# A two-layer hybrid decoder step on one core: order of ScalarE's gate passes, the two mLSTM gate tickets as one, and the order at the start of the page stage

**Trace summary.** The page is one execution under the profiler, slowest core; times in us unless marked ns, Lnnn a source line. Parts: engine busy times, 40 slices in busy tenths (PEclk is TensorE's granted clock), DMA queues, the critical chain, the costliest instruction groups (busy, mean ns, idle before and its releaser), DMA issues.

```text
span 1714.0 us, 25548 instructions
## 1 busy us (share of the span) xinstructions
PE 1630.7 (95%) x9152; PEld 1330.9 (78%) x9152; DVE 760.4 (44%) x1438; ACT 331.5 (19%) x896; POOL 211.5 (12%) x265
## 2 busy tenths in 40 slices
PE   6999999999898999999999999999998889999998
PEld 5888885767767778888878888766687777788887
DVE  4444211667558734442134441138565785344411
ACT  1000001333565300000000000023346551000000
POOL 2000000232435000000000000002314440000000
PEclk9999999999899999999999999999998999999999
DMA  8877452322354458785487765332217353777662
GB/s 290 294 242 244 129 176 91 112 61 78 116 160 146 120 172 294 248 281 136 118 287 260 246 213 146 123 134 87 80 34 224 105 142 118 229 262 245 217 161 63
DMA packets 234789, 295.14 MB, mean 172 GB/s; under 512 B 10216, under 2 KB 215320, under 8 KB 230968
## 3 DMA queue, kind: packets, MB, share of 16 engines
q1 hardware_dynamic: 224480, 196.32, 38.3%
q0 software_dynamic: 8608, 95.79, 16.2%
q10 hardware_dynamic: 1592, 1.61, 0.3%
HBM read 287.43 MB, written 73.33 MB: 210 GB/s over the span
## 4 chain that ended last, share of the span: by engine, by line
PE 84%; DVE 6%; ACT 3%; DVEq 3%; issue 2%; DMA 1%; ACTq 1%
PE bank L1801 37%; PE bank L1818 18%; PE bank L1841 7%; PE bank L2197 4%; PE bank L2255 4%; PE bank L1771 3%; PE bank L1847 2%; PE bank L1995 2%; DVE decs L1494 1%; DVEq L1658 1%; PE bank L1837 1%; DMA cst<-in_constants 1%; ACT TM L1010 1%; PE bank L2075 0%; PE bank L1945 0%
## 5 line engine op out<-in xcount | busy, mean ns | idle before, releaser
L1801 PE MATMUL bank<-h_T,ring 128*128 128x264 f32 x2816 | 635.1, 389 | 8.9 <-DVE h_T L1112 8.9
L1801 PEld LDWEIGHTS bank<-h_T,ring 128*128 128x128 f32 x2816 | 539.9, 192 | 104.4 <-DVE h_T L1112 10.9
L1818 PE MATMUL bank<-act_T,ring 128*128 128x264 f32 x1408 | 313.9, 386 | 0.0
L1818 PEld LDWEIGHTS bank<-act_T,ring 128*128 128x128 f32 x1408 | 267.5, 190 | 45.8
L1119 DVE TENSOR_SCALAR sg<-sg 128x264 f32<-128x264 f32 x88 | 26.3, 298 | 349.2 <-ACT sg L710 349.2
L1121 DVE RECIPROCAL sg<-sg 128x264 f32<-128x264 f32 x88 | 158.7, 1803 | 6.5
L1841 PE MATMUL bank<-ring,h_T 128*128 128x256 f32 (+2 forms) x512 | 156.1, 460 | 3.2 <-DVE h_T L1112 3.2
L710 ACT ACTIVATE sg<-bank 128x264 f32<-128x264 f32 x88 | 34.4, 391 | 605.3 <-PE bank L1801 605.3
L1841 PEld LDWEIGHTS bank<-ring,h_T 128*128 128x128 f32 x512 | 98.0, 196 | 51.6 <-issue 38.2
L2197 PE MATMUL bank<-wuk,TM 128*128 128x260 f32 x512 | 134.7, 409 | 0.0
L1132 DVE SCALAR_TENSOR_TENSOR x_T<-bank,x_T 128x264 f32<-128x264 f32 x32 | 13.8, 432 | 259.4 <-PE bank L1818 259.4
(11 more groups left out here) (427 smaller groups left out, 1499.8 us busy)
## 6 DMA issues: line engine op xcount, KB each, us to landing
ring<-in_w_gate SPq DMA_DIRECT2D x44, 1024.0 KB, 7.7
ring<-in_w_up SPq DMA_DIRECT2D x44, 1024.0 KB, 10.0
ring<-in_w_down SPq DMA_DIRECT2D x64, 704.0 KB, 6.5
out_s_swa_k<-in_cache_swa_k POOLq DMA_DIRECT2D x16, 2047.0 KB, 9.9
out_s_swa_v<-in_cache_swa_v POOLq DMA_DIRECT2D x16, 2047.0 KB, 15.1
ring<-in_w_in SPq DMA_DIRECT2D x16, 1024.0 KB, 6.5
ring<-in_w_in SPq DMA_DIRECT2D x16, 512.0 KB, 4.5
ring<-in_w_out SPq DMA_DIRECT2D x8, 1024.0 KB, 7.4
```

Source lines behind the costliest of these rows:

```text
L1801: last = pe.matmul(bank(2 * q + g, P, NT), w[:, g, c, q * P:(q + 1) * P], h_T[:, c, :], start=(c == 0), stop=(c == KC - 1))
L1818: last = pe.matmul(bank(4 + m % 2, P, NT), w[:, c, :], act_T[:, c, :], start=(c == 0), stop=(c == FT - 1))
```

**Old kernel.**

| | before |
|---|---|
| time, median of 3 | 1714.39 us (1714.0 to 1714.81) |
| the profiled execution: time, span | 1715.91 us, 1714.0 us |
| TensorE matmul busy | 1630.7 us, 95% |
| VectorE busy | 760.4 us, 44% |
| ScalarE busy | 331.5 us, 19% |
| GpSimd busy | 211.5 us, 12% |
| mean granted TensorE clock | 0.978 |
| TensorE's share of the chain that ended last | 84% |

**Computes.**

```python
for l in range(2):                      # DEPTH
    xp, xs = x + 0.5 * swiglu(x)        # prompt 256 rows, sample 8 rows, as 264 columns
    a_*, b_*, c_q, c_k, c_v, c_i, c_f, c_o, d_q, d_f, d_i, d_g = split(rmsnorm(x) @ w_in)
    # A: latent attention; a sample reads 16 pages of 128 latents:
    kn = rmsnorm(einsum('ntc,chd->nthd', lat_all, w_uk)); o_a = attend(qn, qr, kn, kr_all, lat_all, w_uv)
    # B: window attention;  C: mLSTM with gates
    ig = c_i + c_bi; lf_c = log_sigmoid(c_f + c_bf)
    o_c = rmsnorm(mlstm(...)) * c_gout * sigmoid(c_o)
    # D: HGRN2, eight levels of a recurrence over 256 steps
    qd = silu(d_q) * D_DK ** -0.5;  kin = (1 - lb) * sigmoid(-d_f)
    o_d = rmsnorm(hgrn2(...)) * d_gout * silu(d_g)
    x = x + concat([o_a, o_b, o_c, o_d]) @ w_out
    x = x + 0.5 * swiglu(x)
```

**Change tried.** ScalarE's side and the tickets: the query gate's sigmoid is done as three steps with copies between them; `level_exp(l, 3)` stands ahead of `exp_scores(l, 1)`; the input and forget gates of the mLSTM share one ticket, at partitions 0 and 32 of one bank; the last gate is done in two parts, inside the page stage.

```diff
         if n == S_MV:
-            out += [(n, "gate", 0), (n, "gate", 1)]
+            out += [(n, "gate", 0)]
...
+            def query_gates(l, step):
+                if step == 0:
+                    act.wait_ge(sem("gates_bounded"), l * 5 + 2)
+                    act.activation(E1[:, :, :], E1[:, :, :], ACT.Exp, scale=-1.0)
+                elif step == 1:
+                    act.drain()
+                    act.activation(E1[:, :, :], E1[:, :, :], ACT.Ln, bias=1.0)
+                else:
+                    act.drain()
+                    act.activation(E1[:, :, :], E1[:, :, :], ACT.Exp, scale=-1.0).then_inc(sem("dgates"), 1)
...
                 copy_up(l)
-                query_gates(l)
+                query_gates(l, 0)
                 copy_out(l, tk(S_BV, 0), tk(S_BV, 1))
                 copy_up_sample(l)
+                query_gates(l, 1)
                 copy_out(l, tk(S_BV, 1), tk(S_BV, 2))
+                query_gates(l, 2)
                 copy_probs(l, 0)
...
                 copy_out(l, tk(S_MV, 0), tk(S_MV, 2))
+                level_exp(l, 3)
                 exp_scores(l, 1)
-                level_exp(l, 3)
-                copy_out(l, tk(S_MV, 2), tk(S_MV, 4))
+                copy_out(l, tk(S_MV, 2), tk(S_MV, 3))
                 memory_gates(l)
...
                 copy_out(l, tk(S_DG, 0), tk(S_DG, 2))
-                output_gates(l, 1)
                 end_keys(l)
...
                 copy_pages(0, 0)
+                last_gate(l, 0)
...
                         if b == 0 and c == 0:
+                            last_gate(l, 1)
+                        if b == 0 and c == 1:
                             copy_mixed(l)
```

```diff
                         page_sums(l, b, g)
+                        if g == 12 and b > 1:
+                            take_values(l, b - 2)
...
-                        if g == 4 and b > 2:
+                        if g == 6 and b > 2:
                             context(l, b - 3)
...
+                        if b == 0 and g == 4:
+                            sample_gates(l)
+                        if b == 0 and g == 8:
+                            spread(l)
...
-                        if g == 12 and b > 1:
-                            take_values(l, b - 2)
...
-                dve.tensor_tensor(qm[s], rep(TM[s, 2, BQ:BQ + GW], 1, DEC), rep(ident[s, 0:DEC], 2, GW), MUL)
```

TensorE's side:

```diff
                         elif kind == "gate":
-                            last = pe.matmul(tile[0:H, 0:NT], W[:, c, GW + i * H:GW + i * H + H], h_T[:, c, :],
-                                             start=(c == 0), stop=(c == KC - 1))
+                            for j in range(2):
+                                last = pe.matmul(tile[32 * j:32 * j + H, 0:NT], W[:, c, GW + j * H:GW + j * H + H], h_T[:, c, :],
+                                                 start=(c == 0), stop=(c == KC - 1))
...
-                pe.matmul(bank(3, P, 2, GW), ones[s, 0:P], qm[s, 2 * i:2 * i + 2, :], start=True, stop=True)\
-                    .then_inc(sem("q_spread"), 1)
+                for k in range(2):
+                    b = 2 * i + k
+                    last = pe.matmul(bank(3, P, 2, GW)[:, k, :], ident[s, b:b + 1].broadcast_to([DEC, P]), TM[s, 2, BQ:BQ + GW],
+                                     start=True, stop=True)
+                last.then_inc(sem("q_spread"), 1)
...
+                pe.wait_ge(sem("w_in_copied"), (l + 1) * NTK)
                 turn_pages(0, 0)
+                turn_pages(0, 1)
+                end_state(l)
...
-                        if c == 0 and b > 2:
+                        if c == 1 and b > 2:
                             value_sum(l, b - 3)
...
-                        if b == 0 and c == 0:
+                        if b == 0 and c == 1:
                             turn_mixed(l)
+                        if b == 0 and c == 2:
+                            turn_rotary(0)
...
-                project(l, tk(S_MV, 3), tk(S_MV, 4))
+                project(l, tk(S_MV, 3), tk(S_DI, 0))
                 turn_probs(l, 1)
-                project(l, tk(S_MV, 4), tk(S_DI, 0))
                 level(l, 4)
...
                 turn_end(l)
-                end_state(l)
                 latent_samples(l)
```

More of the change, by code:

```diff
@@ L271, in build @@
         KB = cut(hf, 0, K_SLOTS, NPAT, GW)
-        qm = cut(hf, 0, DEC, GW)
         prod = cut(actf, 3072, GW)
@@ L624, in _ @@
                         .then_inc(sem("scratch_stored"), 16)
+                pool.wait_ge(sem("sample_gates"), l + 1)
                 for x, c in ((X_CO, GATE), (X_DG, GATE + GW)):
@@ L728, in copy_out @@
                     elif kind == "gate":
-                        dst, src = sg[0:H, i, :], tile[0:H, 0:NT]
+                        for j in range(2):
+                            last = act.copy(sg[0:H, j, :], tile[32 * j:32 * j + H, 0:NT])
+                        last.then_inc(sem("w_in_copied"), 1)
+                        continue
                     else:
@@ L807, in forget_gates @@
             def forget_gates(l):
-                act.wait_ge(sem("gates_bounded"), l * 4 + 1)
+                act.wait_ge(sem("gates_bounded"), l * 5 + 1)
                 act.activation(E1[:, :, :], FD[:, :, :], ACT.Exp, scale=-1.0)
@@ L819, in forget_log @@
                 act.activation(D1[:, :, :], FD[:, :, :], ACT.Ln).then_inc(sem("forget_log"), 1)
-            def query_gates(l):
-                act.wait_ge(sem("gates_bounded"), l * 4 + 2)
-                sigmoid(E1[:, :, :], E1[:, :, :]).then_inc(sem("dgates"), 1)
+            def query_gates(l, step):
[8 more added lines that the diff above has]
+                    act.activation(E1[:, :, :], E1[:, :, :], ACT.Exp, scale=-1.0).then_inc(sem("dgates"), 1)
             def copy_heads(l, o):
@@ L897, in copy_mixed, with output_gate, last_gate @@
                     act.copy(o_T[:, 4 + 2 * i:6 + 2 * i, 0:SEQ], bank(2 + i, P, 2, SEQ)).then_inc(sem("mixed_turned"), 2)
-            def output_gates(l, o):
-                act.wait_ge(sem("gates_bounded"), l * 4 + (o + 3))
-                v = E1g if o else TM[:, :, GATE:GATE + GW]
+            def output_gate(l):
+                act.wait_ge(sem("gates_bounded"), l * 5 + 3)
+                v = TM[:, :, GATE:GATE + GW]
+                sigmoid(v, v).then_inc(sem("gates_sigmoid"), 1)
+            def last_gate(l, o):
+                v = E1g[:, 2] if o else E1g[:, 0:2]
+                act.wait_ge(sem("gates_bounded"), l * 5 + (o + 4))
                 sigmoid(v, v).then_inc(sem("gates_sigmoid"), 1)
@@ L936, in _ @@
                 copy_out(l, tk(S_MV, 0), tk(S_MV, 2))
+                level_exp(l, 3)
                 exp_scores(l, 1)
-                level_exp(l, 3)
-                copy_out(l, tk(S_MV, 2), tk(S_MV, 4))
+                copy_out(l, tk(S_MV, 2), tk(S_MV, 3))
                 memory_gates(l)
                 level_exp(l, 4)
-                copy_out(l, tk(S_MV, 4), tk(S_DI, 0))
+                copy_out(l, tk(S_MV, 3), tk(S_DI, 0))
                 copy_probs(l, 1)
@@ L953, in _ @@
                 end_decay(l)
-                output_gates(l, 0)
+                output_gate(l)
                 copy_out(l, tk(S_CO, 2), tk(S_DG, 0))
@@ L966, in copy_pages, with copy_rotary @@
                     act.copy(latT[:, 4 * c:4 * c + 4, :], bank(c % 2, P, 4, P)).then_inc(sem("lat_copied"), 1)
+                def copy_rotary(b):
+                    act.wait_ge(sem("kr_turned"), l * DEC + (b + 1))
+                    act.copy(krT, bank(2, P, 4 * P)).then_inc(sem("kr_copied"), 1)
                 def roots(b):
@@ L1000, in _ @@
                             copy_pages(b + 1, 0)
-                        if c == 2:
-                            act.wait_ge(sem("kr_turned"), l * DEC + (b + 1))
-                            act.copy(krT, bank(2, P, 4 * P)).then_inc(sem("kr_copied"), 1)
+                        if c == 2 and b:
+                            copy_rotary(b)
                         for g in range(4 * c, 4 * c + 4, 2):
@@ L1020, in _ @@
                         if b == 0 and c == 0:
+                            last_gate(l, 1)
+                        if b == 0 and c == 1:
                             copy_mixed(l)
+                        if b == 0 and c == 2:
+                            copy_rotary(0)
                         if b and c == 0:
@@ L1252, in latent_qk_rows, with bound_last, bound_gate @@
                     .then_inc(sem("qk_final"), 1)
[L1254 to L1258, removed]
+            def bound_last(l, o):
+                v, src = (E1g[:, 2], TM[:, 2, GATE + GW:]) if o else (E1g[:, 0:2], TM[:, 0:2, GATE + GW:])
+                dve.wait_ge(sem("w_in_copied"), l * NTK + tk(S_DG, 1 + o))
+                dve.tensor_scalar(v, src, X_MIN, None, MAX).then_inc(sem("gates_bounded"), 1)
+            def bound_gate(l):
+                dve.wait_ge(sem("w_in_copied"), l * NTK + tk(S_CO, 2))
+                dve.tensor_scalar(TM[:, :, GATE:GATE + GW], TM[:, :, GATE:GATE + GW], X_MIN, None, MAX)\
```

(49 more changed lines are left out.)

**Estimate beforehand.** The prediction took TensorE to bound the kernel (95% busy, 84% of the chain of waits). Its terms, 9 + 7 + 4 + 4 = 24 us of 1714.4, discounted by 5 us, gave 1695 us, between 1684 and 1706 us.

**Effect.** New time over old: 0.977, so faster.

The changed kernel takes 1676.3 us, the median of 4 runs (1672.5 to 1678.6), beside 1714.6 us before (1714.0 to 1718.3): 38.3 us less, ratio 0.977 with a 95% interval from 0.9745 to 0.9795. The profiled execution took 1678.1 us with a span of 1676.3 us.

What follows compares the result with a forecast made beforehand.

Steps and rivals of the forecast that it cites:

- The start of the pages: Ahead of end_state: two ScalarE gate passes go behind the copy, page turns fill TensorE's 9.5 us wait; 9 us off.
- The gate ticket: Projection: two gates in overlapping column groups cost about one; 3.6 us off per layer, 7 us in all.
- The waits between tickets: Projection: waits at the turn of the probabilities (4.8 us) and the levels (7.1 us) shrink; 4 of 11.9 us off.
- The value sums: Page stage: the 12.8 us wait for VectorE's copy goes, part returns at the next dependence; 4 us off.
- Masking against more matmuls: Page starts: masking leaves VectorE's order, little of it on the path; eight more matmuls a layer in spread_query cancel it.
- The discount of 5 us for waits that reappear: Taken from the 24 us sum, for waits reappearing where VectorE or ScalarE now stands last.
- The strongest way to the other side: VectorE and state loads end the page stage, ScalarE's squares delayed, 17 us unwon, new ticket waits: 1717 us; slower: chance 0.04.

**Why the kernel gained twice what was forecast.**

The kernel gained 38.3 us where 19.4 were forecast. The main cause that the forecast lacked is TensorE's clock: work behind short waits had run mostly at half speed, and with the waits gone it ran at full speed. Over the span three things went: 14.9 us of idle time, 7.3 us of a ticket, and 15.5 us, the largest, that the same work had taken longer at a lower granted clock. Of the 37.7 us of the span 33.8 lie between the projection's first ticket and the pages' first product. With three waits of the kernel before filled with products that nobody reads, and nothing else changed, it took 1704.5 us beside 1717.1, 12.9 us less (ratio 0.9925, 0.9904 to 0.9946).

**The clock, the step that failed.** The sum took each removed wait off at its length and put the work behind it at no gain. In the trace of before, the work behind three of the waits ran at a granted clock of 0.52 to 0.58, mostly 1.2 GHz, and in the changed kernel at 1.00, 2.4 GHz. Over the program TensorE's busy time fell by 22.8 us, of which only 7.3 us are work that went away. The other 15.5 us are the missing term, some 14.6 of them in the two projections. The sign was in the trace of before: `end_state` took 3.67 us for 16 instructions of 64 columns, and the first pages 3.1 to 3.6 us for eight instructions where most later groups took 1.76 us. Not all of the term is explained: level 6 and the ticket behind it gave 1.6 to 1.7 us in each layer though no wait stood right ahead of them, and filling the waits sped them up in layer 0 but not in layer 1. The Trainium skill, TensorE: Matmul & The Clock Gate, section "Part 1: The HAM clock gate", says that an idle array goes to half its clock and that activity brings it back; by that rule a wait costs more than its length. The trace agrees at the waits of 2.09, 2.19 and 4.73 us in layer 1, but level 3 in layer 0 kept its 2.05 us behind a wait of 2.19 us.

**The start of the pages: right mechanism, sized at 9 us.** The forecast had ScalarE's gate passes hold up the copy that `end_state` needs. They did, and the wait of 4.73 us a layer went away completely, 9.5 us in all. With the clock behind it the way to the first page product gained 6.7 to 7.0 us a layer, 13 to 14 us in all, and the first products themselves 3.1 us more (3.61 and 3.12 us before, 1.81 after).

**The gate ticket: 7 us forecast, 7.3 us measured.** Two gates in two column groups of one bank take 32 instructions in 3.73 us by the timeline; one gate alone had taken 16 in 3.72. The Trainium skill, the same page, section "Part 3: Packing small matmuls", says that products into different column groups run together; the trace agrees.

**The waits between tickets: 4 us forecast, 2.6 by length.** The turn of the probabilities lost nearly its whole wait, 4.4 of 4.8 us. The levels together lost none: 7.1 us became 8.9, since in each layer level 3's wait fell from 2.19 to 1.09 us level 4's grew from 0.70 to 2.05, and level 7 has a new one of 0.64. That is 2.6 us of idle time in both layers. The rest is clock: with the query gate's passes in steps alone the kernel took 1708.0 beside 1716.8 us, 9.8 us less by the ratio, and level 3 went from 3.56 to 1.88 us in layer 1 of the changed kernel.

**The value sums: 4 us forecast, about 4 in the changed kernel, which may be luck.** Put back alone in the changed kernel they cost 3.6 us by the ratios, inside the measurement's uncertainty. Moved alone in the kernel before they gained 10 us (6.4 to 13.6). Their wait of 12.8 us went, and in the changed kernel 6.5 us came back ahead of the turn of the tops and 4.0 ahead of `values`, so the mechanism, that part comes back at the next dependence, is right.

**Masking against more matmuls, put at nothing.** The forecast counted eight more matmuls a layer in `spread_query`. They are four (16 instructions more in the program), each of half the columns, and cost no time: 9.0 us for all of them before and after. What the masking's leaving VectorE was worth was not measured alone.

**The discount of 5 us for waits that reappear.** The terms without the ticket came to 17 us, less the discount 12; TensorE's idle time fell by 14.9 us. So beyond what the terms had already allowed for, 2 us reappeared rather than 5.

Without the clock the forecast's own terms come to 22.2 us by the profile (14.9 idle, 7.3 ticket), against the 19.4 us forecast. With it they come to 37.7.

The strongest way to the other side was a page stage bound by VectorE and the state loads, ScalarE's squares delayed by the last gate, and new waits in the tickets, 1717 us. (Its 17 us "at the pages" hold the 4 us between the tickets; the terms at the pages were 13.) It was half there: the page stage of the changed kernel is only 2.1 us shorter, less than the 3.1 us of its first products. But it did not eat the time won ahead of it, and the squares did not hold TensorE up: in layer 0 the chain is TensorE's alone from the first page product, at 441.05 us, to 476.7 us, and in the whole kernel the page products waited 0.3 us for ScalarE.

**What to carry to other kernels.**

Price a wait of TensorE as its length plus what the instructions behind it lose: compare their duration with that of the same shape elsewhere in the trace, or read the granted clock of the few microseconds behind the wait. In a kernel that is 95% busy on TensorE, look at the busy time too, since part of it can be slow work that no view of waits shows. And where a wait can't be removed, work inside it that nobody needs may be worth trying: here ten useless products ahead of `end_state` took 6.9 us off the kernel.

**What was not expected of the hardware.**

A wait as short as 2.09 us was followed by a granted clock of 0.58 over the next 2.3 us. Not every such wait was: in layer 0 of the same trace level 3 took 2.05 us behind its wait of 2.19 us, in layer 1 3.63 us, and in the changed kernel level 4 took 2.05 us behind a wait of 2.05 us. Level 6 in layer 1 ran slow (3.49 us for 2.05) with no wait right ahead of it and kept doing so with three waits filled (3.29 us), while in layer 0 it ran slow before (2.56 us) and at 2.05 us with the waits filled. What besides the wait just ahead of an instruction sets its clock is open.

The changed kernel has slow stretches left. In each layer one group of page products takes 3.7 us with no wait ahead of it (at 467.20 and 1289.77 us), and one takes 3.7 us behind the wait of 3.2 us at `values`. So the page stage still runs at a granted clock of 0.95, and there is time left to win in it.

The kernels of the experiments scattered more between runs than the first three runs of before did (1714.0 to 1714.8 us): the value sums moved alone from 1702.4 to 1712.1 us, and before itself, beside them, from 1712.0 to 1719.1 us. The same feed-forward product took 158.4 us in some runs and 159.9 in others. Differences under some 4 us are therefore not told apart here.
